# Fourteen gated value units as seven products of quarters, with the weight sums set between the taps of a convolution

## The edit

The glu phase joins the phases whose units may be made of seven products; its units 2 to 15 are. With that its blocks use three ring slots, one of them for the "a" units, and the fourth holds the weight sums. The loop over the pairs becomes straight code; between the taps of a pair stand the weight sums of the next pair's two units. VectorE multiplies once per chunk for all 288 tokens, and ScalarE copies the tails and the samples' part. GpSimd does the taps that need only stored rows ahead of the gates, and the few others behind them. The experts' first slots are taken in the order in which the ring's slots come free, and one product of TensorE in the routing (`strip_rows`) moves down by some instructions.

```diff
-GLU_N = 4
+GLU_Q = 8
-SHORT = ("z1", "co", "xbc", "z2", "so", "wo")
-SEVEN = [("z1", 2), ("z1", 3)] + [("co", n) for n in range(8)] + ...
+SHORT = ("glu", "z1", "co", "xbc", "z2", "so", "wo")
+SEVEN = [("glu", n) for n in range(2, 16)] + [("z1", 2), ("z1", 3)] + [("co", n) for n in range(8)] + ...
...
-        SLOT_OF = [(4, 5, 0), (1, 3, 2)]
+        freed = sorted(range(RING - 1), key=lambda s: LAST[s][1])
+        SLOT_OF = [(4, 5, freed[0]), (freed[1], RING - 1, freed[2])]
...
-            stream("glu", last=RING)
+            stream("glu", last=RING - 1)
             sp.dma_start(x_keep, xflat).then_inc(S["x_kept"], 16)
-            stream("glu", first=RING)
+            stream("glu", first=RING - 1)
...
+            def tap(g, k, first, last):
+                c4 = slice(4 * g, 4 * g + 4)
+                w, n = vcol[:, CW0 + k * KC + 4 * g:CW0 + k * KC + 4 * g + 4], last - first
+                acc_, tmp_ = bl(uvs[:, c4])[:, :, :, first:last], bl(tmpc[:, c4])[:, :, :, 0:n]
+                pool.link(gp, gp.tensor_tensor(tmp_, usamp[:, c4, :, k + first:k + last], bc(w, NB, n), ALU.mult))
+                pool.link(gp, gp.tensor_tensor(acc_, acc_, tmp_, ALU.add))
             for g in range(4):
-                for j in range(2):
-                    gp.wait_ge(bank_free[j], use("glu", j, 2 * g + 1))
-                ...
-                for k in range(CK):
-                    ...
+                pool.link(gp, gp.tensor_copy(uvs[:, 4 * g:4 * g + 4], bc(CONF_B[:, 4 * g:4 * g + 4], NS)))
+                for k in range(CK - 1):
+                    tap(g, k, 0, min(NL, CK - 1 - k))
+            ...
+            for g in range(4):
+                gp.wait_ge(S["tails_ready"], 4 * (g + 1))
+                for k in range(CK - NL, CK):
+                    tap(g, k, CK - 1 - k, NL)
+                ins = gp.tensor_copy(vb[:, 4 * g:4 * g + 4, NP:T], uvs[:, 4 * g:4 * g + 4])
...
             def glu_gate(u):
+                if ("glu", u) in ORDER:
+                    hold("glu", u)
                 if u % 2 == 0:
                     return
                 q = u // 2
+                if ("glu", u) in ORDER:
+                    ac.wait_ge(S["joined"], ORDER["glu", u] + 1)
                 for j in range(2):
...
+                    ac.activation(sgl[:, j], bank[2 + j][:, 0:T], ACT.Sigmoid).then_inc(bank_free[2 + j], 1)
+                for j in range(2):
+                    n, c = 2 * (q % 2) + j, 2 * q + j
+                    ac.wait_ge(bank_free[j], use("glu", j, q))
+                    ac.activation(utail[:, c], upad[:, n, NP:], ACT.Copy)
+                    ac.activation(usamp[:, c, :, CK - 1:], ..., ACT.Copy).then_inc(S["tails_ready"], 1)
...
             logits(range(KC - 4, KC))
-            strip_rows()
             ...
             nc.tensor.matmul(bank[6][:, 0:T], ones[:], stat[:], start=True, stop=True).then_inc(bank_ready[6], 1)
+            strip_rows()
             rows_in(0, 3)
...
-            with ve.Fori(0, GLU_N) as i:
-                ...  (four products a chunk, then 31 taps over two chunks, twice)
+            def gated_unit(q):
+                unit_ready("glu", 2 * q)
+                unit_ready("glu", 2 * q + 1)
+                for j in range(2):
+                    ve.wait_ge(bank_free[2 + j], use("glu", 2 + j, q))
+                    if q >= 2:
+                        ve.wait_ge(S["tails_ready"], 2 * (q - 1))
+                    ve.tensor_tensor(upad[:, 2 * (q % 2) + j, CK - 1:], bank[j][:, 0:T], sgl[:, j], ALU.mult).then_inc(
+                        bank_free[j], 1)
+
+            def taps(q, ks):
+                for k in ks:
+                    for j in range(2):
+                        ...  (the same tap as before, at constant addresses)
+
+            released(ve, "ada", 15)
+            for q in range(GLU_Q):
+                gated_unit(q)
+                taps(q, range(5))
+                if q < GLU_Q - 1:
+                    first_sum("glu", 2 * q + 2)
+                    other_sums("glu", 2 * q + 2)
+                taps(q, range(5, 15))
+                if q < GLU_Q - 1:
+                    first_sum("glu", 2 * q + 3)
+                taps(q, range(15, 20))
+                if q < GLU_Q - 1:
+                    other_sums("glu", 2 * q + 3)
+                taps(q, range(20, CK))
...
-            released(ve, "glu", len(UNITS["glu"]) - 1)
             first_sum("z1", 2)
```

More of the change, by code:

```diff
@@ L63 @@
 UNITS = dict(PHASES)
-SHORT = ("z1", "co", "xbc", "z2", "so", "wo")
-SEVEN = [("z1", 2), ("z1", 3)] + [("co", n) for n in range(8)] + [("xbc", n) for n in range(12)] + [("z2", n) for n in range(4)]
+SHORT = ("glu", "z1", "co", "xbc", "z2", "so", "wo")
+SEVEN = [("glu", n) for n in range(2, 16)] + [("z1", 2), ("z1", 3)] + [("co", n) for n in range(8)] + [("xbc", n) for n in range(12)] + [("z2", n) for n in range(4)]
 SEVEN += [("so", n) for n in range(1, 8)] + [("wo", n) for n in range(1, 7)]
@@ L238, in hybrid_step @@
         usamp = carve(t, KC, NB, CK - 1 + NL); t += KC * NB * (CK - 1 + NL)
-        upad = carve(t, 4, CK - 1 + NP); t += 4 * (CK - 1 + NP)
-        sgl = carve(t, 4, T); t += 4 * T
+        upad = carve(t, 4, CK - 1 + T); t += 4 * (CK - 1 + T)
+        sgl = carve(t, 2, T); t += 2 * T
         utail = carve(t, KC, CK - 1 + NS); t += KC * (CK - 1 + NS)
-        assert t == TMP + 7640
+        assert t <= TMP + 7640
+        t = TMP + 7640
         cT = carve(t, KC, NSEQ); t += KC * NSEQ
@@ L308, in hybrid_step @@
                 [(0, halves(work, at_r))]]
-        RHS = {"z1": in_x, "co": in_z, "xbc": in_x, "z2": in_x, "so": in_h, "wo": in_w}
+        RHS = {"glu": in_x, "z1": in_x, "co": in_z, "xbc": in_x, "z2": in_x, "so": in_h, "wo": in_w}
         fold_rows = xg
@@ L408, in hybrid_step @@
             "tail_rows e_arg pooled vb_free ada_used part_ready dcol_ready "
-            "x_kept wsum_ready wsum_used rsum_ready held joined").split()}
+            "x_kept tails_ready wsum_ready wsum_used rsum_ready held joined").split()}
         slot_loaded += [sem(f"slot_loaded{s}") for s in (4, 5)]
@@ L794, in _ @@
             pool.link(gp, gp.memset(zeros, 0.0))
-            for g in range(4):
-                for j in range(2):
-                    gp.wait_ge(bank_free[j], use("glu", j, 2 * g + 1))
-                c4 = slice(4 * g, 4 * g + 4)
-                acc_s, tmp_s = uvs[:, c4], tmpc[:, c4]
-                pool.link(gp, gp.tensor_copy(acc_s, bc(CONF_B[:, c4], NS)))
-                for k in range(CK):
[L802 to L808, removed]
+            def tap(g, k, first, last):
[4 more added lines that the diff above has]
+                pool.link(gp, gp.tensor_tensor(acc_, acc_, tmp_, ALU.add))
+            for g in range(4):
+                pool.link(gp, gp.tensor_copy(uvs[:, 4 * g:4 * g + 4], bc(CONF_B[:, 4 * g:4 * g + 4], NS)))
+                for k in range(CK - 1):
+                    tap(g, k, 0, min(NL, CK - 1 - k))
+            gp.dma_start(y_rows.rearrange("(p r) n -> p r n", p=P),
+                         zeros.unsqueeze(1).broadcast_to([P, 9, HALF])).then_inc(S["state_copy"], 16)
+            for g in range(4):
[3 more added lines that the diff above has]
+                ins = gp.tensor_copy(vb[:, 4 * g:4 * g + 4, NP:T], uvs[:, 4 * g:4 * g + 4])
             ins.then_inc(S["vsamp_ready"], 1)
@@ L1028, in glu_gate @@
                 q = u // 2
+                if ("glu", u) in ORDER:
+                    ac.wait_ge(S["joined"], ORDER["glu", u] + 1)
                 for j in range(2):
[L1030 to L1034, removed]
+                    ac.wait_ge(bank_ready[2 + j], use("glu", 2 + j, q))
+                    if q:
+                        ac.wait_ge(bank_free[j], use("glu", j, q - 1))
+                    ac.activation(sgl[:, j], bank[2 + j][:, 0:T], ACT.Sigmoid).then_inc(bank_free[2 + j], 1)
[3 more added lines that the diff above has]
+                    ac.activation(utail[:, c], upad[:, n, NP:], ACT.Copy)
+                    ac.activation(usamp[:, c, :, CK - 1:], upad[:, n, CK - 1 + NP:].rearrange("p (b l) -> p b l", b=NB),
+                                  ACT.Copy).then_inc(S["tails_ready"], 1)
             def to_buffer(name, dst, func):
@@ L1467, in seven @@
                 (a_, ka), (b_, kb) = banks_of(n)
-                rsum = {"z1": 1, "co": 2, "xbc": 2, "z2": 2, "so": 3, "wo": 4}[name]
+                rsum = {"glu": 1, "z1": 1, "co": 2, "xbc": 2, "z2": 2, "so": 3, "wo": 4}[name]
                 def product(bank_, q, weights, right, first=False, last=False):
@@ L1582, in conv_sums @@
                 if u == 1:
-                    for j in range(2):
-                        pe.wait_ge(bank_free[j], use("glu", j, 2 * GLU_N - 1))
+                    pe.wait_ge(S["tails_ready"], KC)
                     for q in range(4):
@@ new lines, in gated_unit @@
+            def gated_unit(q):
[10 more added lines that the diff above has]
+                    for j in range(2):
+                        c = 2 * q + j
```

(11 more changed lines are left out.)

## The computation

```
D = 2048; tokens = 256 (prompt) + 8 x 4 (samples) = 288; float32 throughout
mod = silu(c) @ w_ada + b_ada
h = rmsnorm(x) * (1 + sc1) + sh1
z, xbc, dt, glu_in, gate_ssd, gate_conf = split(h @ w_in)
u_a, u_g = split(glu_in, 2)                  # 2048 channels each
u = u_a * sigmoid(u_g)                       # the gated value
v, state = causal depthwise conv of u, 31 taps (samples: behind their stored 30 rows)
v = silu(layernorm(v))
conf_branch = v @ w_conf_out
ssd_branch = scan(conv(xbc), dt) ... @ w_ssd_out
x += g1 * ((sigmoid(gate_ssd) * ssd_branch + sigmoid(gate_conf) * conf_branch) @ w_o)
x += g2 * experts(norm(x))                   # 32 experts, 2 of 8 in one of 4 groups for a token
```

## Where the time went without the edit

| | before |
|---|---|
| time, median of 3 runs | 2038.26 us (2037.63 to 2043.76) |
| profiled execution: its time, its span | 2043.09 us, 2041.0 us |
| busy: TensorE, VectorE, ScalarE, GpSimd | 1857.6, 990.4, 268.3, 291.9 us |
| TensorE busy from 200 to 500 us of the span | 300 of 300 us, granted clock 1.00 |
| VectorE busy from 200 to 500 us | 195.9 us |
| a group of four glu-phase units returns every | 48.59 us |
| a 2 MB block of the input projection, from issue to landing | 9.4 us (median) |
| transfers from 1530 us to 1990 us | 398 to 425 GB/s |

### Its profile

The page is one execution under the profiler, slowest core; times in us unless marked ns, Lnnn a source line. Parts: engine busy times, 40 slices in busy tenths (PEclk is TensorE's granted clock), DMA queues, the critical chain, the costliest instruction groups (busy, mean ns, idle before and its releaser), DMA issues.

```text
span 2041.0 us, 36543 instructions
## 1 busy us (share of the span) xinstructions
PE 1857.6 (91%) x14721; PEld 1465.2 (72%) x14721; DVE 990.4 (49%) x1987; ACT 268.3 (13%) x669; POOL 291.9 (14%) x458
## 2 busy tenths in 40 slices
PE   7699999999999999999999999999979897777774
PEld 3167777777689988998776768889867675555552
DVE  3136757575654467674655664544333322323224
ACT  1010000001410011212222220021211100000002
POOL 1032423324200000000211210020001111111111
PEclk9699999999999999998999999999979989999997
DMA  9985755554565656657545436765279999999984
GB/s 382 395 304 166 258 171 184 183 186 145 180 248 193 226 206 249 230 183 240 153 124 149 130 106 248 263 239 165 93 278 421 422 422 424 425 419 412 398 358 168
DMA packets 243979, 517.65 MB, mean 254 GB/s; under 512 B 18079, under 2 KB 208731, under 8 KB 213715
## 3 DMA queue, kind: packets, MB, share of 16 engines
q1 hardware_dynamic: 233053, 499.47, 66.7%
q0 software_dynamic: 10784, 16.21, 2.2%
HBM read 501.06 MB, written 39.51 MB: 265 GB/s over the span
## 4 chain that ended last, share of the span: by engine, by line
PE 73%; DMA 21%; DVE 2%; ACT 1%; issue 1%; SPq 1%; POOL 0%; DVEq 0%; POOLq 0%; ACTq 0%
PE bank L1472 26%; PE bank L1419 22%; DMA ring<-in_w_exp_down 14%; PE bank L1728 6%; DMA ring<-in_w_ada 5%; PE bank L2010 4%; PE bank L2033 3%; PE bank L1447 3%; PE bank L1743 1%; PE bank L1714 1%; PE bank L1760 1%; DMA ring<-in_w_conf_out 1%; PE bank L1995 1%; PE bank L1721 1%; DMA work<-y_rows 1%
## 5 line engine op out<-in xcount | busy, mean ns | idle before, releaser
L1419 PE MATMUL bank<-hT,ring 128*128 128x288 f32 x1664 | 409.1, 409 | 3.1 <-DVE hT L2205 3.1
L1419 PEld LDWEIGHTS bank<-hT,ring 128*128 128x128 f32 x1664 | 317.4, 191 | 97.6 <-issue 10.1
L1472 PEld LDWEIGHTS bank<-work,ring 128*128 128x128 f32 x1904 | 234.7, 190 | 11.5 <-issue 10.3
L1472 PE MATMUL bank<-work,ring 128*128 128x144 f32 x1904 | 239.2, 287 | 0.8 <-ACT ring L987 0.8
L1472 PE MATMUL bank<-hT,ring 128*128 128x144 f32 x1312 | 171.2, 288 | 0.0
L1472 PEld LDWEIGHTS bank<-hT,ring 128*128 128x128 f32 x1312 | 165.0, 191 | 7.9 <-issue 7.7
L1472 PE MATMUL bank<-xT,ring 128*128 128x144 f32 x1152 | 147.5, 287 | 0.0
L2010 PE MATMUL bank<-work 128*64 128x128 f32 x2048 | 121.6, 279 | 24.9 <-DMA work<-in_w_exp_up 12.6
L1472 PEld LDWEIGHTS bank<-xT,ring 128*128 128x128 f32 x1152 | 144.2, 191 | 0.0
L2033 PE MATMUL bank<-ring,work 128*64 128x512 f32 x512 | 116.9, 598 | 28.6 <-DMA ring<-in_w_exp_down 25.9
L2010 PE MATMUL bank<-ring,work 128*64 128x128 f32 x2048 | 118.7, 275 | 26.6 <-DMA ring<-in_w_exp_gate 12.3
(11 more groups left out here) (450 smaller groups left out, 1909.0 us busy)
## 6 DMA issues: line engine op xcount, KB each, us to landing
ring<-in_w_in SPq DMA_DIRECT2D x52, 2048.0 KB, 9.4
ring<-in_w_ada SPq DMA_DIRECT2D x48, 2048.0 KB, 12.6
ring<-in_w_exp_down SPq DMA_DIRECT2D x32, 2048.0 KB, 27.9
work<-in_w_exp_gate SPq DMA_DIRECT2D x16, 2048.0 KB, 27.9
work<-in_w_exp_up SPq DMA_DIRECT2D x16, 2048.0 KB, 27.9
ring<-in_w_exp_gate SPq DMA_DIRECT2D x16, 2048.0 KB, 27.8
ring<-in_w_exp_up SPq DMA_DIRECT2D x16, 2048.0 KB, 27.7
ring<-in_w_conf_out SPq DMA_DIRECT2D x8, 2048.0 KB, 9.3
```

The lines of the kernel that those rows point to most:

```text
L1419: mm = nc.tensor.matmul(bank[b][:, 0:T], ring[:, s, kk, j * P:(j + 1) * P], rhs[:, kk], start=(kk == 0), stop=(kk == KC - 1))
L1472: mm = nc.tensor.matmul(bank_[:, HT * q:HT * (q + 1)], weights(kk), right(kk), start=first and kk == 0, stop=last and kk == HK - 1, skip_g ...
```

## Timing with the edit

New time over old: 0.992, so faster.

| | before | after |
|---|---|---|
| time, median | 2040.3 us (2037.6 to 2043.8, 4 runs) | 2023.5 us (2017.5 to 2033.3, 4 runs) |
| ratio of the times, 95% interval | | 0.992 (0.9898 to 0.9941) |
| the same kernels in a second set of runs | 2040.6 us (11 runs) | 2023.5 us (2017.0 to 2027.8, 6 runs), ratio 0.9912 (0.9893 to 0.9931) |
| traced executions: time, span | 2043.1, 2041.0 us | 2033.3, 2031.4 us; a second one 2025.5, 2023.6 us |

The kernel is about 17 us faster. Its first trace is of the slowest of its executions, and a second one is used beside it; "the first trace" and "the second trace" are those of the kernel after.

A forecast was written before the change was run, and what follows sets the result against it. The prediction took TensorE to set the pace in the gated-value stretch, if VectorE follows. Its terms were -23 + 9 - 2 - 4 = -20 us, giving 2018 us, between 2005 and 2031 us.

The forecast's parts named there:

- VectorE's lag: Gated-value stretch: TensorE waits in the early pairs for weight sums queued behind taps; 9 us lost in all.
- The gain of the units: Gated-value stretch: fourteen units built as seven quarter products, 13.92 us each instead of 15.59 us, give back about 23 us.
- The step that failed: GpSimd does nearly all its taps at once, without waiting for the gates; some two and a half early pairs disturbed.
- The end of the convolution: Behind the stretch: the last convolution, now quiet, ends sooner and the layer norm's sums wait less; 2 us back.
- The experts' slots: Last output unit: three of four early loads move ahead, so the store of the rows meets less traffic; 4 us.
- The rival: Gated-value stretch: GpSimd slows VectorE's sums, taps delay every unit's; seven periods of some 51 us, about 2052 us; slower 0.06.

## Afterwards

### Why the forecast of 20 us was nearly met, and which of its steps failed

The forecast was 2018 us (2005 to 2031), from 23 us gained by the cheaper units, 9 us lost to VectorE's lag, 2 us gained by an earlier end of the convolution and 4 us by the experts' slots. The kernel took 2023.5 us, 17 us less than before. Two of its executions were traced, the slowest (2033.3 us, the first trace) and one near the median (2025.5 us, the second). **The main cause of that outcome: fourteen units at 13.8 us instead of 15.6 us give 25 us back, of which the early work of GpSimd takes 14 us away again in the execution near the median and 26 us in the slowest, by slowing VectorE (7 us) and by delaying a store that ScalarE waits for (7 and 19 us); the earlier loads of the experts give about 6 us.**

- *The gain of the units* was right in mechanism and a little small: two of these units take 27.55 us here (158.97 to 186.52 us in the first trace), 13.78 us each, not the 13.92 us of the unit that the sum was made with. A group of four units returns every 45.0 us instead of 48.59 us wherever nothing disturbs it, 25 us in seven groups. With GpSimd's early taps left out all seven groups took 45.0 us and the kernel 2006.4 us.

- *VectorE* was sized nearly right. The forecast was 38 us of work for a pair of channel chunks that GpSimd leaves alone and 49 us for one that it disturbs, with two and a half pairs disturbed. With GpSimd's early taps left out VectorE was busy 37.8 to 38.5 us of each 45 us. In the first trace GpSimd's early taps run from 146 to 300 us, over some three pairs, and VectorE took 50.3 us from the first tap of one pair to the first tap of the next (194.5 to 244.8 us). TensorE lost 6.6 to 7.6 us in the second and third of the seven groups, against 9 us forecast. Here is VectorE's share of the first three groups, from 158 to 299 us, in the second trace (columns as window, TensorE, weight loads, VectorE, ScalarE, GpSimd, granted clock, share and GB/s of transfers):

```profile
158.00:203.00 45.00, 45.00 (x306) 39.88 (x304) 43.94 (x78) 3.56 (x12) 39.17 (x74) 1.00 0.57 187
203.00:249.00 46.00, 44.92 (x304) 39.74 (x303) 44.98 (x77) 3.56 (x12) 40.31 (x73) 1.00 0.56 184
249.00:299.00 50.00, 45.25 (x304) 39.79 (x303) 48.84 (x85) 3.26 (x11) 43.68 (x79) 1.00 0.52 170
```

  VectorE is busy nearly all of each window, and the window grows as its lag does. In the first of these groups TensorE waits for no sum yet: VectorE is falling behind in it, and the waits come in the two behind.

- *The step that failed* is the one that let GpSimd do its taps first and counted only VectorE's lag for it. The same move puts GpSimd's store of zeros (to the experts' output rows) behind those taps, from 228 to 297 or 300 us. ScalarE waits for that store before its fourth conformer gate unit, and it does its work in order, so the copies of held quarters, which TensorE needs, stand behind that wait. That cost 7.2 us in one trace and 19.2 us in the other (a group of 52.2 and of 64.2 us instead of 45.0). With the store alone moved ahead of the taps the group took 45.1 us and the kernel 2016.4 us, 7 us less. With ScalarE's wait alone moved to a later unit the group still took 52.6 us, since the store then held up a weight block for 4.4 us; how the cost divides between the wait and the traffic in a usual execution stays open. The two kernels showed the danger beforehand: a wait that both have, and a store that stands behind 62 of GpSimd's tap instructions in the one and behind 240 in the other.

- *The end of the convolution* gave back 0.3 us, not 2 us. From the unit behind the stretch to the next unit of seven products it is 47.4 us (499.99 to 547.36 us, first trace), 47.7 us before. The chain of waits goes there through ScalarE's adaLN modulation, stores of rows and a block of adaLN weights (13.0 us, 13.3 us before); the convolution did not end last before either, so its earlier end was worth nothing.

- *The experts' slots* were right in mechanism, and worth more: 5.2 and 5.7 us in the two traces between the last output unit and the first expert, and 6 us (2035.6 us) when the kernel before was given the new slots and the new place of the strip's product alone, against 4 us forecast. Three of four loads now run under the last two output units, and the store of the rows lands in 4.1 us instead of 11.3 us. Taken out of the kernel after, the slots cost 11.6 us between the medians (2035.1 against 2023.5 us), of which the traces show 5.0 to 5.4 us at this place; where the rest lies is not shown. Behind the first expert nothing changed: from there to the end it takes 535 to 536 us in both kernels.

- The rival, seven slow groups of 51 us each and 2052 us in all, did not come: GpSimd does slow VectorE's weight sums, from 1.23 us to between 1.29 and 1.44 us, but its work was over at 300 us, and from 365 us on every group took 45.0 us.

So the total came near the forecast partly by luck: a loss that was not seen, 7 us in a usual execution, and 2 us that did not come at the end of the convolution met gains that were sized 2 us too small twice and a loss sized 2 us too large. In one traced execution the unseen loss was 19 us and the stretch as a whole gained nothing.

### What to carry to other kernels

When work is moved ahead in an engine's order, ask what stands behind it in the same order: each instruction pushed back, a store above all, may be one that another in-order engine waits for, and the wait then holds everything behind it on that engine too. Work that is put early on GpSimd to make a late end short is not free while VectorE is the engine near its limit; it may be better spread into the stretches where VectorE has room, which no run here tried. Loads that wait in one queue for different buffers should stand in the order in which those buffers come free.

### What the runs showed of the hardware

GpSimd and VectorE slow each other, both ways. From 216 to 231 us of the first trace, beside GpSimd's instructions of 128 elements, VectorE's taps start 0.54 to 0.60 us apart, against 0.39 us without GpSimd at work; beside its shorter ones, of 96 to 32 elements, it is 0.40 to 0.55 us. GpSimd's own instructions grow when a weight sum of VectorE runs beside them, from 0.5 to 1.3 us. GpSimd in the run with the store moved ahead of the taps; the third line stands beside a sum, the others beside taps (L805 multiplies, L806 adds):

```profile
217.40 0.48 POOL L805 TENSOR_TENSOR work<-work,vcol 128x128 f32<-128x128 f32 x1
217.95 0.52 POOL L806 TENSOR_TENSOR work<-work 128x128 f32<-128x128 f32 x1
218.55 1.26 POOL L805 TENSOR_TENSOR work<-work,vcol 128x128 f32<-128x128 f32 x1
219.89 0.52 POOL L806 TENSOR_TENSOR work<-work 128x128 f32<-128x128 f32 x1
```

The Trainium skill states under "GPSIMD Engine Reference", section 1 (Specifications), that GpSimd's SBUF interfaces are shared with VectorE, with contention where a VectorE instruction has two inputs in SBUF or runs in a 2-port perf mode. This case agrees for the first kind: the taps and the weight sums both have two such inputs, and both grew, by up to half for the taps and by 0.06 to 0.22 us for the sums. The first tap of a chunk, with one such input, grew as well, from 0.41 us to between 0.56 and 0.70 us in the pairs from 194 to 296 us; whether it runs in such a mode is not shown here.

A long stall of TensorE cost more than its length. After 16.4 us without work its granted clock was 0.50 (the level of 1.2 GHz) from 325 to 329 us, and the first 32 quarter products took 6.75 us instead of 4.08 us; in the second trace, after 4.8 us without work, it was 0.50 from 314.5 to 318 us, and they took 6.37 us. After shorter waits for weight sums it went both ways: behind one of 1.26 us, at 225 us of the first trace, 16 products took 2.23 us, as at a group's start, but behind one of 1.90 us, at 268 us, the granted clock was 0.50 from 270 to 272 us and 32 products took 5.83 us. In the second trace the same products took 4.16 us behind a wait of 1.87 us. That slower stretch cost nothing, as the next weight sum came no sooner: the group took 50.3 us both times, and TensorE's next wait was 1.18 us in the first trace and 2.87 us in the second.
